# Reordering the opening of a two-block transformer kernel: weights first, norm vector behind the transposes, angles on GpSimd

**Trace summary.** The page is one execution under the profiler, slowest core; times in us unless marked ns, Lnnn a source line. Parts: engine busy times, 40 slices in busy tenths (PEclk is TensorE's granted clock), DMA queues, the critical chain, the costliest instruction groups (busy, mean ns, idle before and its releaser), DMA issues.

```text
span 785.4 us, 9549 instructions
## 1 busy us (share of the span) xinstructions
PE 736.2 (94%) x3559; PEld 601.1 (77%) x3559; DVE 503.7 (64%) x745; ACT 374.9 (48%) x607; POOL 89.8 (11%) x118
## 2 busy tenths in 40 slices
PE   4899999999999999999999978899798999999996
PEld 3798988777777778888887757697576888888885
DVE  5754356655568778787576776857678766444534
ACT  4642255555673645445345444543453546534431
POOL 2441000110040200000000030001102122100000
PEclk9998799999999999999999999999999999999998
DMA  9866452313344688676777576563433984554411
GB/s 326 271 214 204 132 201 56 107 54 107 108 146 176 215 318 300 242 265 226 231 268 258 210 205 225 177 241 113 157 107 106 346 296 141 183 206 163 168 53 53
DMA packets 78717, 148.73 MB, mean 189 GB/s; under 512 B 3284, under 2 KB 13824, under 8 KB 78544
## 3 DMA queue, kind: packets, MB, share of 16 engines
q1 hardware_dynamic: 76464, 142.85, 52.4%
q0 software_dynamic: 1776, 4.58, 2.2%
q10 hardware_dynamic: 432, 0.70, 0.3%
HBM read 147.07 MB, written 1.05 MB: 189 GB/s over the span
## 4 chain that ended last, share of the span: by engine, by line
PE 73%; DVE 12%; ACT 5%; issue 4%; DMA 3%; POOL 2%; SPq 0%; DVEq 0%; ACTq 0%; POOLq 0%
PE bank L975 20%; PE bank L977 20%; PE bank L976 20%; DVE weights_low L1632 5%; PE bank L948 3%; PE bank L1048 2%; ACT weights_high L1277 2%; PE bank L1090 2%; DMA raw_weights<-in_w_in 1%; DMA raw_weights<-in_w_gate 1%; PE bank L1131 1%; PE bank L1168 1%; DVE ada_acc L1853 1%; DVE uT_low L1637 1%; PE bank L1092 1%
## 5 line engine op out<-in xcount | busy, mean ns | idle before, releaser
L1632 DVE TENSOR_TENSOR weights_low<-raw_weights,weights_high 128x1024 fp32r<-128x1024 f32 (+4 forms) x222 | 259.9, 1183 | 165.4 <-ACT weights_high L1277 161.1
L1277 ACT ACTIVATE weights_high<-raw_weights 128x1024 fp32r<-128x1024 f32 (+4 forms) x222 | 224.3, 1020 | 155.9 <-PE bank L977 149.0
L975 PE MATMUL bank<-weights_high,uT_high 128*128 128x512 f32 (+4 forms) x672 | 269.1, 400 | 13.6 <-DVE uT_low L1637 6.3
L977 PE MATMUL bank<-weights_low,uT_high 128*128 128x512 f32 (+4 forms) x672 | 257.4, 383 | 0.0
L976 PE MATMUL bank<-weights_high,uT_low 128*128 128x512 f32 (+4 forms) x672 | 257.0, 382 | 0.0
L975 PEld LDWEIGHTS bank<-weights_high,uT_high 128*128 128x128 f32 x672 | 128.3, 191 | 40.3 <-issue 14.1
L977 PEld LDWEIGHTS bank<-weights_low,uT_high 128*128 128x128 f32 x672 | 128.3, 191 | 24.2
L976 PEld LDWEIGHTS bank<-weights_high,uT_low 128*128 128x128 f32 x672 | 128.4, 191 | 22.1 <-issue 2.2
L975 PE MATMUL bank<-weights_high,hidden_high 128*128 128x512 f32 x216 | 86.5, 400 | 0.5 <-DVE weights_low L1632 0.5
L977 PE MATMUL bank<-weights_low,hidden_high 128*128 128x512 f32 x216 | 85.7, 397 | 0.0
L976 PE MATMUL bank<-weights_high,hidden_low 128*128 128x512 f32 x216 | 84.9, 393 | 0.0
(11 more groups left out here) (252 smaller groups left out, 612.1 us busy)
## 6 DMA issues: line engine op xcount, KB each, us to landing
raw_weights<-in_w_ff SPq DMA_DIRECT2D x32, 1024.0 KB, 5.5
raw_weights<-in_w_in SPq DMA_DIRECT2D x24, 1024.0 KB, 6.1
raw_weights<-in_w_ada SPq DMA_DIRECT2D x24, 1024.0 KB, 7.4
raw_weights<-in_w_gate SPq DMA_DIRECT2D x10, 1024.0 KB, 5.5
raw_weights<-in_w_up SPq DMA_DIRECT2D x10, 1024.0 KB, 5.4
raw_weights<-in_w_down SPq DMA_DIRECT2D x10, 1024.0 KB, 5.8
raw_weights<-in_w_out SPq DMA_DIRECT2D x8, 1024.0 KB, 5.1
raw_weights<-in_w_in SPq DMA_DIRECT2D x4, 528.0 KB, 6.2
```

The lines of the kernel that those rows point to most:

```text
L975: tensor.matmul(dst, xh, wh, start=start, stop=False)
L977: last = tensor.matmul(dst, xh, wl, start=False, stop=stop)
L1277: return scalar.activation(dst, src, ACT.Copy, **scaled)
L1632: v.tensor_tensor(w_low, src, w_high.bitcast(F32), ALU.subtract).then_inc(lows.up(u), 1)
```

**Starting point.**

| what | value |
|---|---|
| median of 3 executions | 788.94 us (786.42 to 792.47) |
| the profiled execution, its span | 786.77 us, 785.4 us |
| TensorE busy | 736.2 us (94%) |
| VectorE, ScalarE, GpSimd busy | 503.7, 374.9, 89.8 us |
| TensorE's granted clock, 0 to 61 us | 0.99 to 1.00 |
| granted clock, 61 to 72 us and 72 to 100 us | 0.70 and 0.82 |
| DMA, 8 to 22 us | 383 to 386 GB/s |

**Reference program.**

```python
def rms_norm(x, g):
    xf = x.astype(jnp.float32)
    y = xf * lax.rsqrt(jnp.mean(xf * xf, axis=-1, keepdims=True) + NORM_EPS)
    return (y * g.astype(jnp.float32)).astype(x.dtype)

def rope_tables(positions, dim):
    inv_freq = 1.0 / (ROPE_THETA ** (jnp.arange(0, dim, 2, dtype=jnp.float32) / dim))
    ang = positions.astype(jnp.float32)[..., None] * inv_freq
    return jnp.cos(ang), jnp.sin(ang)
...
u = rms_norm(h, attn_norm_g[layer])
# hybrid_mixer
(dq, dk, dv, nq, kc_, vc_, ks_, vs_, kw_, vw_, ngate, mgate) = jnp.split(u @ w_in, split_at, axis=-1)
dq = apply_rope(dq.reshape(B, S, DIFF_HEADS, 2, dh), c4, s4)
...
```

**Patch.** The weights of `kva` come in four loads instead of two, between the two row tiles of `x`, which come in halves. The norm vector is loaded as eight rows and transposed into columns; `x` is transposed as it landed, and VectorE multiplies by the columns when it evacuates the transposes; the split then reads that tile. Five products of zeros open TensorE's program. The rotary angles move from VectorE to GpSimd, small constants to other queues, and both evacuations of `kva`, as well as the tables and masks, to later steps.

```diff
-        plan.split(name, w_in, c0, n, i % 2, "u")
+        plan.split(name, w_in, c0, n, i % 2, "u", per_slab=2 if name == "kva" else 4)
...
-    tt.add("gain_x", 0)
+    def turn_x(t, h):
+        tt.in_bank("tr", "turn_x", t, h)
+        tt.add("gain_x", t, h)
+
+    tt.add("warm_up")
     tt.add("count_turns")
-    turn("x", 0, 0)
-    turn("x", 0, 1)
-    tt.low_through(SPLIT_UNITS - 1)
-    tt.add("gain_x", 1)
+    tt.in_bank("aux", "gain_columns")
+    tt.add("square_x", 0)
+    turn_x(0, 0)
+    turn_x(0, 1)
+    tt.add("split_x", 0, 0)
+    tt.low_through(0)
+    tt.add("split_x", 0, 1)
+    tt.low_through(1)
     for h in range(2):
-        tt.put_off(2 + h, turn, "x", 1, h)
-    tt.add("take_turns_off")
-    tt.add("round_masks")
-    for t in range(NT):
-        tt.add("square_x", t)
-        scale("x", t)
-    tt.add("zero_dqT")
-    tt.put_off(4, tt.add, "rotation_tables")
+        tt.put_off(3 + 2 * h, turn_x, 1, h)
+        tt.put_off(3 + 2 * h, tt.add, "split_x", 1, h)
+    tt.put_off(6, tt.add, "late_constants")
+    scale("x", 0)
+    tt.put_off(9, tt.add, "square_x", 1)
+    tt.put_off(9, scale, "x", 1)
+    tt.put_off(10, tt.add, "rotation_tables")
+    tt.put_off(20, tt.add, "round_masks")
+    tt.put_off(20, tt.add, "zero_dqT")
...
-        def empty(t):
+        def empty(t, late=True):
+            if name == "kva" and late:
+                tt.put_off((7, 4)[t], empty, t, False)
+                return
...
+                if kind == "warm_up":
+                    tensor.wait_ge(*warm_zero[0])
+                    for _ in range(5):
+                        tensor.matmul(banks[7].ap[:, 0:2 * P], warm[:, 0:P], warm, start=True, stop=True)
...
+                elif kind == "split_x":
+                    t, h = key
+                    scalar.wait_ge(*emptied("turn_x", t, h))
+                    copy(uT_h[:, 4 * h:4 * h + 4, rows(t)], x_tiles(t, h)).then_inc(x_high.up((t, h)), 1)
...
                 elif kind == "gain_x":
...
+                    v.tensor_tensor(x_tiles(t, h), transposed_bank(4, "turn_x", t, h),
+                                    g_cols[:, 4 * h:4 * h + 4].unsqueeze(2).to_broadcast([P, 4, P]), ALU.mult).then_inc(
+                                        in_bank("turn_x", t, h).semaphore, 1)
+
+                elif kind == "split_x":
+                    t, h = key
+                    v.wait_ge(*x_high[t, h])
+                    v.tensor_tensor(uT_l[:, 4 * h:4 * h + 4, rows(t)], x_tiles(t, h),
+                                    uT_h[:, 4 * h:4 * h + 4, rows(t)].bitcast(F32), ALU.subtract).then_inc(x_low.up((t, h)), 1)
...
-            scalar.dma_start(row_a[:, :], io["attn_norm_g"].to_broadcast([P, D])).then_inc(attn_gain_landed.semaphore, 16)
...
+                elif kind == "count_turns":
+                    pool.wait_ge(*pos_landed.full)
+                    pool.wait_ge(*angles_landed.full)
```

More of the change, by code:

```diff
@@ L70, in slab, with split @@
         return len(self.slabs) - 1
-    def split(self, name, w, c0, n, pair, source, starts=None, before=None):
+    def split(self, name, w, c0, n, pair, source, starts=None, before=None, per_slab=4):
         rows = w.shape[0] // P
         units = []
-        for k0 in starts or range(0, rows, 4):
-            kn = min(4, rows - k0)
+        for k0 in starts or range(0, rows, per_slab):
+            kn = min(per_slab, rows - k0)
             if before and k0 in before:
@@ L318, in lambda_and_vectors @@
         tt.in_bank("tr", "vectors")
-    tt.put_off(12, lambda_and_vectors)
+    tt.put_off(14, lambda_and_vectors)
     def empty_projection(name):
-        def empty(t):
+        def empty(t, late=True):
+            if name == "kva" and late:
+                tt.put_off((7, 4)[t], empty, t, False)
+                return
             tt.add("empty", name, t)
@@ L592, in build @@
         cst = sb("constants", [P, consts.shape[1]])
+        g_cols = sb("attn_norm_g_columns", [P, KD])
         ident = cst[:, 0:P]
@@ L652, in build @@
         inv = mb("score_scales", [P, 4, 2])
+        g_rows, warm = E[0:KD, 0, 2 * P:3 * P], E[:, 3, 0:2 * P]
+        taken_off = E[:, 1, P:2 * P].rearrange("p (t s d) -> p t s d", t=NT, s=2)
         angles = E[:, 0, 0:NT * 2 * HALF].rearrange("p (t s d) -> p t s d", t=NT, s=2)
@@ L721, in build @@
         products = signal("products_done", each("mm"))
-        turned = signal("transposes_done", steps_of("turn", "heads_T", "sources_T", "keys_T", "vectors", "probs_T", "cmp_T",
+        turned = signal("transposes_done", steps_of("turn", "gain_columns", "turn_x", "heads_T", "sources_T", "keys_T", "vectors", "probs_T", "cmp_T",
                                                     "gates_rows", "gates_columns", "turn_qk"))
@@ L738, in build @@
         masks_rounded = signal("masks_rounded", [0])
+        x_high = signal("x_high_ready", each("split_x"))
         x_squared = signal("x_squared", range(NT))
@@ L756, in build @@
         lows = signal("weights_low_ready", each("low"))
-        x_gained = signal("x_gained", range(NT))
-        angles_ready = signal("angles_ready", [0])
+        warm_zero = signal("warm_up_zeroed", [0])
+        x_low = signal("x_low_ready", each("split_x"))
         mean_ready = signal("mean_square_ready", each("scale"))
@@ L795, in build @@
         rms_ready = signal("inverse_rms_ready", each("scale"))
+        angles_ready = signal("angles_ready", [0])
         dqT_zero = signal("diff_qT_zeroed", [0])
@@ L808, in build @@
         hidden2_squared = signal("hidden2_squared", [(i, t) for i in range(DFF2 // BANK) for t in range(NT)])
-        x_landed = [Landing(sem(f"x{t}_landed")) for t in range(NT)]
+        x_landed = [[Landing(sem(f"x{t}_{h}_landed")) for h in range(2)] for t in range(NT)]
         angles_landed, ident_landed, attn_gain_landed, masks_landed = (
@@ L867, in input_ready @@
                 return pooled_low[t] if group else emptied("turn", "heads", t)
-            return emptied("turn", {"u": "x"}.get(source, source), t, group)
+            if source == "u":
+                return x_low[t, group]
+            return emptied("turn", source, t, group)
         def turn_source(name, a, b=None):
-            if name in ("x", "ffn", "mix2", "ffn2"):
+            if name in ("ffn", "mix2", "ffn2"):
                 return xn[:, a, half(b)]
@@ L884, in turn_target @@
         def turn_target(name, a, b=None):
-            in_h, in_l, k0 = inputs[{"x": "u"}.get(name, name)]
+            in_h, in_l, k0 = inputs[name]
             t = b if name in ("merged", "hidden", "hidden2") else a
@@ L888, in turn_target @@
             if k is None:
-                k = 4 * (b if name in ("x", "ffn", "mix2", "ffn2") else a)
+                k = 4 * (b if name in ("ffn", "mix2", "ffn2") else a)
             m = turn_source(name, a, b).shape[1] // P
@@ L894, in transposed_bank, with x_tiles @@
             return in_bank(*tenant).ap[:, 0:n * P].rearrange("p (k n) -> p k n", k=n)
+        def x_tiles(t, h):
+            return xn[:, t, half(h)].rearrange("p (k n) -> p k n", k=4)
         def probs_tiles(n):
@@ L919, in sync_program, with load_x @@
         def sync_program(sync):
-            sync.dma_start(x[:, 0, :], x_in[0, rows(0), :]).then_inc(x_landed[0].semaphore, 16)
-            sync.dma_start(cst[:, 0:P], consts[:, 0:P]).then_inc(ident_landed.semaphore, 16)
+            def load_x(t):
+                for h in range(2):
+                    sync.dma_start(x[:, t, half(h)], x_in[0, rows(t), half(h)]).then_inc(x_landed[t][h].semaphore, 16)
+            load_x(0)
             ada_of = {c["slabs"][0]: name[3:].split("_") for name, c in plan.chunks.items() if name[:3] == "ada"}
@@ L925, in sync_program @@
             for i, slab in enumerate(plan.slabs):
-                if i == 1:
-                    sync.dma_start(x[:, 1, :], x_in[0, rows(1), :]).then_inc(x_landed[1].semaphore, 16)
+                if i == 4:
+                    load_x(1)
                 old = i - RAW_SLABS
@@ L950, in transposes @@
                 last.then_inc(turned.up(step), 1)
-            tensor.wait_ge(*ident_landed.full)
             for step in stages:
                 kind, *key = step
-                if kind == "mm":
+                if kind == "warm_up":
+                    tensor.wait_ge(*warm_zero[0])
+                    for _ in range(5):
+                        tensor.matmul(banks[7].ap[:, 0:2 * P], warm[:, 0:P], warm, start=True, stop=True)
+                elif kind == "gain_columns":
+                    for old in vacant(*step):
+                        tensor.wait_ge(*old)
+                    tensor.wait_ge(*ident_landed.full)
+                    tensor.wait_ge(*attn_gain_landed.full)
+                    transposes([g_rows], in_bank(*step), step)
+                elif kind == "turn_x":
+                    t, h = key
+                    for old in vacant(*step):
+                        tensor.wait_ge(*old)
+                    tensor.wait_ge(*x_landed[t][h].full)
```

(65 more changed lines are left out.)

**Outcome.** The kernel now needs 1.4% more time.

The changed kernel takes 798.76 us (798.53 to 799.10) against 789.83 us before: a ratio of 1.0141, 95% interval 1.0109 to 1.0172. It is slower, by 8.9 us in the medians and 11 us by the ratio. (The text ahead speaks of eight weight slots; the program has five. No term of the sum rests on it.)

A forecast was written before the change was run, and what follows sets the result against it. The prediction took TensorE to bound the kernel nearly throughout, so only an earlier `dq` start saves time. First product near 9 us instead of 12.6 and `dq` near 21 us, 7 us earlier, gave 782 us, range 776.5 to 787.

The forecast's parts named there:

- the sum: Opening up to `dq`: first product near 9 us instead of 12.6, `dq` starting near 21 us, 7 us earlier.
- the moment at which the second projection, `dq`, starts: End of the opening, 28.22 us before the change: time can be saved only by bringing this start forward.
- `dq` would start 7 us sooner: Second projection, after the opening: it starts near 21 us, 7 us earlier.
- The first product: Opening, first row tile: the first weight product comes near 9 us instead of 12.6.
- the warm-up products help: Opening: early products took 0.52 us, later ones 0.34; if the warm-up does not hold, about 3 us are lost.
- The waits for the second row tile: Before `dq`: TensorE waits once or twice for the second tile's gain and split, some 3 us in all.
- a start won would be kept to the end: From `dq` on: TensorE is bound nearly throughout, so starting `dq` 7 us earlier shortens the whole, to 782 us.
- The way to the other side: Middle of `dq`: TensorE waits as long as it saved, plus a little, 790 us; slower by over 1% had chance 0.05.
- GpSimd's angles: Middle of `dq`: the angles come late and the delayed evacuation holds ScalarE and VectorE, giving 790 us.

**Why the prediction was wrong.**

**The main cause is a PSUM bank clash 500 us behind the opening, which the prediction did not look for.** It held that time could be saved only through the moment at which the second projection, `dq`, starts, and it looked for a loss only in the middle of `dq`. It drew this from a stretch of 10.8 us in which TensorE is always busy; in the second block's mixer TensorE was busy for only 25.38 of 30.94 us before the change, so what it waits for counts there too. The change adds one user to the two auxiliary PSUM banks (buffers that TensorE's products land in), which are given out in turn, and so moves every later auxiliary product to the other bank. In the second mixer the pooling products then share a bank with attention numerators that VectorE is still taking out; they wait up to 3.4 us each time, 9.0 us in all. TensorE is idle there for 5.45 us more than before, and busy for 3.26 us more with the same work, since the clock falls to 0.50 with these waits, for 6.8 us in all. Moving the turn on by one in the kernel before, with nothing else changed, took it from 788.01 to 798.75 us. Putting it back in the changed kernel took that from 798.76 to 789.58 us. That is 9 to 11 us, the whole of the measured loss: what is left, 789.58 against 788.01 us, is within the noise (ratio 1.0012, 0.9994 to 1.0031).

**That `dq` would start 7 us sooner, near 21 us, was wrong by 5 us.** It started at 26.12 us, 2.1 us sooner. The first product was forecast near 9 us and came at 9.53. From there to `dq` the sum allowed 12 us; it took 16.6. Two terms were mis-sized, by 2.7 and 1.1 us; the remaining 0.8 us were not taken apart:

- The prediction said that the warm-up products help, and that about 3 us are lost if they do not hold. They did not hold. TensorE was idle for 2.86 us between the transposes and the first weight product, its clock was at 1.2 GHz from 8.45 to 15.28 us, and the first 18 products came every 0.32 us instead of 0.17: 18 x 0.15 = 2.7 us. With products of zeros put into that gap, on top of the bank turn put back, the earlier zeroing and the last part of `x` sooner, the clock stayed at 2.4 GHz there and the first products came every 0.17 us. The Trainium skill, page "TensorE: Matmul & The Clock Gate", section "Why this matters for your kernels", says that long idle gaps between bursts of matmuls throw the clock back; this trace agrees in kind, since the clock fell within the 2.86 us.
- The waits for the second row tile were put at some 3 us in all. They were 1.1 and 3.0 us. The longer one was a matter of order: in VectorE's list a weight split for `dq`, 1.22 us and itself late, stood ahead of the last gain of `x`. One step sooner, on top of the bank turn put back and the earlier zeroing, brought `dq` to 21.43 us and the kernel from 787.62 to 783.09 us.

**That a start won would be kept to the end was right in kind and too high in size.** With the bank turn put back, the zeroing early and the last part of `x` sooner, `dq` started 6.8 us ahead of the kernel before, and the median was 783.09 us against its 787.14, 4.1 us less. Some 2.4 us went in `kvb`, the projection behind `dq`: TensorE was idle there for 1.6 us more than before, 1.4 us of it one wait for VectorE, and the rest are mainly transposes that the later steps moved in there.

**The way to the other side was half seen.** The prediction named GpSimd's angles as what could hold ScalarE in the middle of `dq`, with 790 us. It was another move to a later step that did it: the zeroing of the query tile, put off by 20 product steps, came at 44.47 us instead of 21.18. ScalarE waited 4.51 us, TensorE stalled for 3.79 us, and the clock fell behind the stall (0.50 from 52.8 to 56.2 us). With the zeroing early and the banks back the kernel took 787.62 us instead of 789.58 with the banks back alone: 2.0 us in the medians, not the 3.8 us of the stall, since part of the wait moved into `kvb`.

So the change had a gain in it: with the bank turn put back, the zeroing earlier, the last part of `x` one step sooner and the products of zeros in the gap, each an edit of one to three lines, the same opening takes 779.61 us, 0.9889 of the time before. As made, in the profiled executions, 2.1 us of it reached `dq`, the late zeroing and the lower clock turned that into a loss of 5 us by 70 us, the bank clash added 8.7 us, and 1.7 us came back later. In the medians that loss of the opening does not stand out of the noise; the bank clash does.

**What to carry to other kernels.**

Where buffers or banks are handed out in turn, one more user at the start changes every later assignment: list the assignments before and after, and look for fixed owners among them. A step that is put off is put off in its engine's queue too, so look at who is behind it and who waits for it. Where waits open in a dense stretch, ask what the clock does behind them: here it added 3.3 us to 5.4 us of idle time. A warm-up of TensorE did not keep the clock up here when the engine was idle for the last 2.9 us before the first real work; with 0.7 us it did.

**What the runs showed of the hardware.**

- The first four operations of GpSimd on the angles, 128x32 each, took 4.68 us, where VectorE took 0.68 us for the same four. That is no steady rate: one by one they took 1.61, 0.96, 1.80 and 0.36 us, and the next two, of 128x64, 0.57 us together, where VectorE took 0.30. What held the first ones is not shown, and the profile's spans on GpSimd are rough. The changed kernel:

```profile
8.58 4.68 POOL L2138 TENSOR_SCALAR rows_c_d<-constants,small 128x32 f32<-128x32 f32 x4
13.34 0.57 POOL L2141 TENSOR_SCALAR rows_c_d<-rows_c_d 128x64 f32<-128x64 f32 x2
```

The kernel before:

```profile
8.25 0.68 DVE L1655 TENSOR_SCALAR rows_c_d<-constants,small 128x32 f32<-128x32 f32 x4
8.96 0.30 DVE L1658 TENSOR_SCALAR rows_c_d<-rows_c_d 128x64 f32<-128x64 f32 x2
```

- The clock also falls where TensorE is not idle at all. From 57 to 73 us it is busy for 16.00 of 16.00 us in both kernels, with a granted clock of 0.79 before and 0.69 in the changed kernel. Every kernel run here has such stretches of 1.2 GHz between 50 and 100 us, at other places and lengths; what sets them was not settled, and they put some us between kernels that differ in nothing else there. In the second mixer it is another matter: the three kernels with the bank clash have stretches of 1.2 GHz between 530 and 580 us (6.8, 6.8 and 10.2 us in all), the five without it have none.
